# Prompt attentions of a two-layer decoder step: TensorE walks tiles in pairs, value products alternating between the two column halves

### Which function is being tuned?

```python
s = jnp.einsum('btghd,btkgd->btghk', qg, k_sel) * HEAD_DIM ** -0.5      # first layer
p = masked_softmax(s, ...)
o = jnp.einsum('btghk,btkgd->btghd', p, v_sel)
...
o_c = jnp.einsum('btghn,bngd->btghd', p_c, v_cmp)                       # second layer: compressed
o_s = jnp.einsum('btghk,bgtkd->btghd', p_s, v_s)                        # selected
o_w = jnp.einsum('btghs,bsgd->btghd', p_w, vw_span)                     # window
o = g[..., 0:1] * o_c + g[..., 1:2] * o_s + g[..., 2:3] * o_w
```

### What was edited?

PE's loop no longer goes by tiles but by steps. `in_steps` makes a step of each pair of tiles (side 0 and side 1 of a head pair and branch); a short tile is a step by itself. In step n PE computes the scores of the step's tiles, then turns the tiles of step n - 2, then multiplies the values of step n - 3. The value products of a step's two tiles alternate: chunk 0 of side 0, chunk 0 of side 1, chunk 1 of side 0, and so on. The ring of turned tiles grows from three to four; in `c_att` the fourth lies in the table `sin`. On ACT and DVE the order by tiles stays, with the writes of a finished group to `x_hi` and `x_lo` one tile later.

```diff
-TURN_P = 4
-VALUE_P = 6
+TURN_P, TURN_S = 4, 2
+VALUE_P, VALUE_S = 6, 3
+
+def in_steps(tiles):
+    steps = []
+    for j, t in enumerate(tiles):
+        if isinstance(t, Short) or t.side == 0:
+            steps.append([j])
+        else:
+            steps[-1].append(j)
+    return steps
...
-    n_t, n_prob, n_probT = len(tiles), 6, 3
+    n_t, n_prob, n_probT = len(tiles), 6, 4
...
+            probT.append(c.k("sin")[:, 0:NB * P].rearrange("p (k q) -> p k q", k=NB))
...
-                    for i, (lhsT, rhs) in enumerate(products):
-                        last = pe.matmul(out, lhsT, rhs, start=t.first and i == 0,
-                                         stop=t.last and i == len(products) - 1, skip_group_check=True)
-                    last.then_inc(valued, 1)
-
-                for j in range(n_t + VALUE_P):
-                    if j < n_t:
-                        scores(j)
-                    if 0 <= j - TURN_P < n_t:
-                        turn(j - TURN_P)
-                    if j >= VALUE_P:
-                        values(j - VALUE_P)
+                def values(step):
+                    for j in step:
+                        wait_moved(pe, j)
+                    if step[0] in shorts:
+                        return
...
+                    for both in zip(*(products(j) for j in step)):
+                        for out, lhsT, rhs, start, stop, ends in both:
+                            last = pe.matmul(out, lhsT, rhs, start=start, stop=stop, skip_group_check=True)
+                            if ends:
+                                last.then_inc(valued, 1)
+
+                for n in range(len(steps) + VALUE_S):
+                    if n < len(steps):
+                        for j in steps[n]:
+                            scores(j)
+                    if 0 <= n - TURN_S < len(steps):
+                        for j in steps[n - TURN_S]:
+                            turn(j)
+                    if n >= VALUE_S:
+                        values(steps[n - VALUE_S])
...
-                    while done < n_groups and group_end[done] <= j - VALUE_P - 1:
+                    while done < n_groups and group_end[done] <= j - VALUE_P - 2:
                         dve.wait_ge(top, done + 1)
...
-                    while done < n_groups and group_end[done] <= j - VALUE_P:
+                    while done < n_groups and group_end[done] <= j - VALUE_P - 1:
                         act.wait_ge(valued, through(group_end[done]))
```

More of the change, by code:

```diff
@@ L1507, in stage_attend_prompt @@
     top, rest, link, stacked, late_set = sem("top"), sem("rest"), sem("link"), sem("stacked"), sem("late_set")
-    n_t, n_prob, n_probT = len(tiles), 6, 3
+    n_t, n_prob, n_probT = len(tiles), 6, 4
     shorts = [j for j, t in enumerate(tiles) if isinstance(t, Short)]
+    steps = in_steps(tiles)
     group_end = [max(j for j, t in enumerate(tiles) if j not in shorts and t.group == g) for g in range(n_groups)]
@@ L1528, in stage_attend_prompt @@
         prob = [prob_own[:, i, :] for i in range(n_prob - 3)] + [x[:, 0:SEQ] for x in (c.x_sum, c.sq_sum, c.shift)]
-        probT = sb("probT", [P, n_probT, NB, P])
+        own_T = sb("probT", [P, n_probT - len(shorts[0:1]), NB, P])
+        probT = [own_T[:, i, :, :] for i in range(n_probT - len(shorts[0:1]))]
         peak, total, inv = (sb(n, [P, 8]) for n in ("peak", "total", "inv"))
         if shorts:
+            probT.append(c.k("sin")[:, 0:NB * P].rearrange("p (k q) -> p k q", k=NB))
             shortT = c.k("cos")[:, 0:4 * P].rearrange("p (n k q) -> p n k q", n=2, k=2)
@@ L1572, in turn, with products @@
                     last.then_inc(turned, 1)
[L1574 to L1577, removed]
+                def products(j):
                     t = tiles[j]
[L1579 to L1583, removed]
+                    mine = [(lhsT, probT[j % n_probT][:, k, :]) for k, lhsT in t.values]
@@ L1584, in values @@
                     if t.short:
                         n, chunk, lhsT = t.short
-                        products = [(lhsT, shortT[:, n % 2, chunk, :])] + products
-                    for i, (lhsT, rhs) in enumerate(products):
-                        last = pe.matmul(out, lhsT, rhs, start=t.first and i == 0,
-                                         stop=t.last and i == len(products) - 1, skip_group_check=True)
-                    last.then_inc(valued, 1)
-                for j in range(n_t + VALUE_P):
-                    if j < n_t:
-                        scores(j)
-                    if 0 <= j - TURN_P < n_t:
-                        turn(j - TURN_P)
-                    if j >= VALUE_P:
-                        values(j - VALUE_P)
+                        mine = [(lhsT, shortT[:, n % 2, chunk, :])] + mine
@@ new lines, in products @@
+                    return [(OB(t.group)[rows_of(t.side)], lhsT, rhs, t.first and i == 0, t.last and i == len(mine) - 1, i == len(mine) - 1)
+                            for i, (lhsT, rhs) in enumerate(mine)]
+                def values(step):
[3 more added lines that the diff above has]
+                        return
+                    group = tiles[step[0]].group
+                    if group >= 2 and tiles[step[0]].first:
+                        pe.wait_ge(rest, group - 1)
+                        pe.wait_ge(top, group - 1)
+                    for both in zip(*(products(j) for j in step)):
[3 more added lines that the diff above has]
+                                last.then_inc(valued, 1)
@@ L1610, in move @@
                         eng.wait_ge(valued, through(j - n_probT))
-                    dst = probT[:, j % n_probT, 0:t.n_chunk, :]
+                    dst = probT[j % n_probT][:, 0:t.n_chunk, :]
                 copy(dst, TB(j)[:, 0:t.n_chunk * P].rearrange("p (k n) -> p k n", n=P)).then_inc(moved[t.mover], 1)
@@ L1647, in _ @@
                 done = 0
-                for j in range(n_t + VALUE_P + 2):
+                for j in range(n_t + VALUE_P + 4):
                     if j < n_t:
```

### What did one profiled run look like?

The page is one execution under the profiler, slowest core; times in us unless marked ns, Lnnn a source line. Parts: engine busy times, 40 slices in busy tenths (PEclk is TensorE's granted clock), DMA queues, the critical chain, the costliest instruction groups (busy, mean ns, idle before and its releaser), DMA issues. The chain is left out here.

```text
span 1797.7 us, 31467 instructions
## 1 busy us (share of the span) xinstructions
PE 1641.1 (91%) x12463; PEld 1517.0 (84%) x12465; DVE 785.9 (44%) x1492; ACT 642.3 (36%) x1273; POOL 316.1 (18%) x407
## 2 busy tenths in 40 slices
PE   7997498999999899989966899998798999998997
PEld 6997367899999899979956677775598999998996
DVE  3586663533323323355328554443345323332335
ACT  3523462332222212155417655553234222221222
POOL 3600532300000002210034233331051000000210
PEclk9999698899999999989977899999798999999998
DMA  5531002223232232223342130002222232323321
GB/s 160 134 85 50 2 1 83 59 71 93 82 92 83 79 97 81 71 47 83 95 123 72 48 117 24 1 1 66 86 70 63 82 93 82 93 70 97 86 76 50
DMA packets 246154, 132.43 MB, mean 74 GB/s; under 512 B 41077, under 2 KB 243945, under 8 KB 245865
## 3 DMA queue, kind: packets, MB, share of 16 engines
q1 hardware_dynamic: 242184, 124.24, 24.2%
q0 software_dynamic: 3872, 6.91, 1.3%
HBM read 124.81 MB, written 10.43 MB: 75 GB/s over the span
## 5 line engine op out<-in xcount | busy, mean ns | idle before, releaser
L227 PE MATMUL ps<-x_hi,w_hi 128*128 128x272 f32 x2224 | 464.5, 290 | 10.2 <-DVEq L857 4.2
L231 PE MATMUL ps<-x_hi,w_lo 128*128 128x272 f32 x2224 | 462.4, 289 | 0.0
L229 PE MATMUL ps<-x_lo,w_hi 128*128 128x272 f32 x2224 | 460.8, 289 | 0.0
L237 ACT ACTIVATE w_hi<-w_raw 128x1024 fp32r<-128x1024 f32 (+1 forms) x179 | 199.6, 1115 | 581.6 <-PE ps L231 575.6
L244 DVE TENSOR_TENSOR w_lo<-w_raw,w_hi 128x1024 fp32r<-128x1024 f32 (+1 forms) x167 | 223.5, 1338 | 350.0 <-ACT w_hi L237 350.0
L227 PEld LDWEIGHTS ps<-x_hi,w_hi 128*128 128x128 f32 x2224 | 351.8, 189 | 15.4 <-issue 7.1
L229 PEld LDWEIGHTS ps<-x_lo,w_hi 128*128 128x128 f32 x2224 | 351.7, 190 | 0.0
L231 PEld LDWEIGHTS ps<-x_hi,w_lo 128*128 128x128 f32 x2224 | 349.4, 190 | 0.0
L227 PE MATMUL ps<-h_hi,w_hi 128*128 128x272 f32 x704 | 148.5, 293 | 9.6 <-DVEq L1073 9.6
L231 PE MATMUL ps<-h_hi,w_lo 128*128 128x272 f32 x704 | 147.7, 292 | 0.0
L229 PE MATMUL ps<-h_lo,w_hi 128*128 128x272 f32 x704 | 147.1, 291 | 0.0
(11 more groups left out here) (455 smaller groups left out, 2389.5 us busy)
## 6 DMA issues: line engine op xcount, KB each, us to landing
w_raw<-in_ffn_w_gate SPq DMA_DIRECT2D x44, 512.0 KB, 3.6
w_raw<-in_ffn_w_up SPq DMA_DIRECT2D x44, 512.0 KB, 3.7
w_raw<-in_ffn_w_down SPq DMA_DIRECT2D x32, 704.0 KB, 4.3
w_raw<-in_ab_w_in SPq DMA_DIRECT2D x17, 512.0 KB, 4.0
w_raw<-in_c_w_in SPq DMA_DIRECT2D x13, 512.0 KB, 3.6
w_raw<-in_c_w_in SPq DMA_DIRECT2D x16, 256.0 KB, 3.4
w_raw<-in_c_w_out SPq DMA_DIRECT2D x32, 128.0 KB, 2.7
w_raw<-in_ab_w_in SPq DMA_DIRECT2D x10, 256.0 KB, 3.5
```

Of the source, the lines that this page charges most:

```text
L227: pe.matmul(out, c.w_hi[:, slot, k, :], x_hi[:, k0 + k, cols], start=first, stop=False)
L229: pe.matmul(out, c.w_hi[:, slot, k, :], x_lo[:, k0 + k, cols], start=False, stop=False)
L231: last = pe.matmul(out, c.w_lo[:, slot, k, :], x_hi[:, k0 + k, cols], start=False, stop=end)
L237: return act.activation(c.w_hi[:, slot, 0:kt, :], c.w_raw[:, slot, 0:kt, :], ACT.Copy, scale=scale)
```

### How fast was the old version?

| what | us |
|---|---|
| median of 3 runs (1805.31 to 1808.38) | 1805.66 |
| profiled execution: span from first to last instruction | 1797.7 |
| what lies around the span, median less span | 8.0 |
| PE busy in the span (91%) | 1641.1 |
| DVE, ACT, POOL busy | 785.9, 642.3, 316.1 |
| `a_att`, about 214 to 270 us: length | 56 |
| `c_att`, about 1000 to 1236 us: length | 236 |

### Faster or slower?

New time over old: 0.9713, so faster.

The changed kernel takes 1754.86 us (median of 4 runs, 1747.26 to 1757.18) where the kernel before takes 1805.49 in the same series (1798.58 to 1808.38): a ratio of 0.9713, 95% interval 0.9686 to 0.9741, or 50.6 us less. Forecast were 56.4 us less.

What follows compares the result with a forecast made beforehand. PE was taken to bound both stages. Overlap 51.0 and visits 25.6 make 76.6 us, less 3.2 (search), 5 (late work), 11 (short tiles) and 1 (the end): 56.4 us saved, 1749.3 us, range 1736 to 1768.

Steps and rivals of the forecast that it cites:

- The overlap: Value products in `c_att` and `a_att`: the two sides' halves run beside each other, so 464 of 928 cost nothing, 51.0 us.
- the first rival: Value products: halves alternate but run one at a time, so only visits are saved; 1791 us, chance 4%.
- The visits: PE entering and leaving the values, once per step instead of per tile: 80 visits saved at 0.32 us, 25.6 us.
- The late work: Copies and subtractions on ACT and DVE in blocks 0 and 1 of section 0, `c_att`: gives back 5 us.
- The short tiles: PE waits for ACT's and DVE's moves behind seven short tiles, 1.6 us each: gives back 11 us.
- steps around the short tiles: Turns lag three tiles there while ACT moves by four: stalls of 1.2 us before a turn, 0.6 before values.
- `a_att` (about 11 us): The stage `a_att` was to become about 11 us shorter.
- the search of the sample group: First two blocks of `a_att`: DVE's busy time limits what PE can save, giving back 3.2 us.
- No stalls: Rival: ACT and DVE run far enough ahead around short tiles and under the late work; 1733.3 us, chance 15%.
- Lockstep: Rival: PE waits in every step for a move behind an exponential of the same step; slower, 1825 us, chance 3%.
- Stalls twice as large: Rival: stalls of 40.4 us instead of 20.2, as POOL's scaling comes late as well; 1769.5 us, chance 13%.

Runs made afterwards that it cites:

- E1: The changed kernel with a step's value products run side 0 first, then side 1, instead of alternating: 1770.09 us, ratio 0.9815 to the kernel before.
- E3: Against the changed kernel, PE walks tiles again for scores and turns; only values go by alternating pair: 1738.24 us, once more 1741.21 us.
- E5: E3 with the late work moved to blocks 2 and 3 of section 0, subtractions two tiles behind their copies instead of four: 1743.69 us.
- E4: The changed kernel with the late work moved to blocks 2 and 3 of section 0, subtractions two tiles behind their copies instead of four: 1751.84 us.
- E7: E3 with the late work spread over blocks 0 to 3 of section 0, one copy and one subtraction for every 3.75 tiles: 1739.38 us.
- E2: The changed kernel with ACT and DVE moving tiles by PE's steps, PE's loop left as changed: 1742.69 us, ratio 0.9659 to the kernel before.
- E6: The changed kernel with the first score matmul of tiles 8 to 19 of `c_att` issued twice as filler for PE: 1748.49 us.

### Why was the prediction right, and where it was off?

**The overlap (51.0 us) was right.** In the step shown matmuls start every 0.055 us from its first value product to its last (the prediction's 928 products are matmul records, two for each product). The lower bound of 0 and the first rival are out. The 0.055 us also speaks against the rule in the Trainium skill's "TensorE: Matmul & The Clock Gate" ("Part 3: Packing small matmuls — row/col tiling", The mechanism) that weight loads overlap running matmuls only between different row groups, as both halves use all 128 rows. By E1 putting the runs side by side seems worth more than the alternation.

**The visits (0.32 us each) were a little too dear.** With 2 x 0.99, ten products at 0.11 and one visit the prediction had 3.40 us for a step of branch 0, and by the same sum 3.18 for one of branch 1; measured 3.45 and 3.23. In E3, where PE walks tiles, the same stretches take 3.40 and 3.19, as forecast, so the 0.05 us come with the walk in steps. Over the 51 steps behind the first stretch they make an estimated 2.0 to 2.6 us, as the smaller blocks lack 0.04 us a step (in block 2 a pair of tiles took 3.73 us before and a step takes 2.68 on the mean, 1.05 saved of 1.09).

**The late work (5 us) came out in size, but not by its mechanism alone.** The forecast for the stretch to the mask of block 2 is 12.2 saved, less 5 for late work, 1.6 for the one short tile in it, and 2.6 for three steps whose values fall behind that mask (three eighths of 7.0): 3.0. Measured 3.3. E5 against E3 puts the late work at 5.2 in blocks 0 and 1, but together with the second fall of PE's clock, which was not foreseen. In block 1 the fall alone costs 1.8 us (E4), half of the late work alone 1.9 (E7). Whether the late work alone would have cost the 5 us stays open, and that the number came out is to that extent luck.

**The short tiles (11 us) lack a wait.** The mechanism is shown: the waits stand where the forecast had them, and with E2 most of them go and 9.6 us come back. But from block 2 on the prediction's own terms without waits give 52.1 us (in `c_att` 42.2 for the overlap and 64 x 0.32 = 20.5 for visits, less 9.6 of them in the first stretch and 1 at the end); 36.9 were measured. So 15.2 are missing, where the forecast had 9.6 for six short tiles. The list of waits shows only 9.9 of them, because it counts a wait from the modelled end of the matmul ahead. The turn at 1162.94 waits 1.14 us by the list, but starts 1.41 behind the matmul ahead of it (the third of the row at 1161.30), where turns otherwise start 0.11 apart: it costs 1.30. Counted so by starts (against 0.11 from turn to turn, 0.07 from a mask to a turn and 0.20 from a turn to values), the 19 waits from block 2 on cost 12.5 us and the eight that E2 keeps 3.9; the difference is the 8.6 that E2 returns there. Of the 12.5, 9.6 stand at the two places of the forecast, as much as it had (0.6 of that waits for POOL and not for a move). The other 2.9 are a third wait behind each short tile (by the list 0.29 us in block 3, up to 0.4 in block 2), which the prediction's step "steps around the short tiles" lacks. With the 2.0 to 2.6 of the steps, 0.1 to 0.7 of the 15.2 us stay unexplained.

**`a_att` (about 11 us) was right.** Measured 10.0, with the lower clock over its first microseconds (the first score took 0.55 us, before 0.36). In E4, which leaves `a_att` as in the changed kernel and where its first score took 0.36, it lasted 41.0 us, 11.3 less than before. That the search of the sample group gives back the 3.2 us in it was not tested by itself.

**The rivals.** *No stalls*, at 1733, is what E2 and E3 come near to: 1738 to 1743. *Lockstep* is out: from block 2 on, the steps away from the short tiles have no wait. *Stalls twice as large*, at 1769.5, is out by the time and by the waits, 13.0 us by the list in all of `c_att`.

### What carries over to other kernels?

When one engine changes its walk from tiles to groups of tiles, its lag behind the others becomes uneven wherever a group is smaller, and the engines that free its buffers must change their order with it; here that took back 9.6 us of the 49.8 that E2 gains in `c_att`, and one table mended it. Pair only the operations that gain from it (values), and leave the rest in the order that the neighbours follow. Work put on an engine that is idle on the mean still costs time when it stands ahead of something that the bound engine waits for, and a maker and a user of a result that are moved to another place need the distance they had: with two tiles less of it, DVE stood still for 6.6 us in E4.

### What did the runs show of the hardware?

Two column halves that use all 128 rows run beside each other, a matmul every 0.055 us (1175.50 to 1176.32) against 0.11 in one half. Where they stand one behind the other in the program, the second half starts while the first still has three matmuls to start (E1, 1190.34 to 1190.67). Across the halves, then, matmuls do not start in the order of the program.

The granted clock fell a second time about 10 us after it had risen at the start of `c_att`, in the changed kernel, E1, E2, E3 and E4, and 13.6 us after it in E6; not before the change, nor in E5 and E7. In E4 PE had been busy for the whole time ahead of it:

```profile
996.00:1006.00 10.00, 10.00 (x93) 7.70 (x92) 5.57 (x26) 5.18 (x27) 4.13 (x10) 1.00 0.13 39
1006.00:1012.90 6.90, 6.50 (x33) 4.40 (x32) 3.62 (x17) 3.50 (x14) 2.71 (x5) 0.51 0.00 1
```

In E7 PE was less busy over twice that time behind the rise, and the clock stayed at the upper level:

```profile
1006.40:1016.60 10.20, 9.42 (x82) 7.21 (x81) 6.45 (x26) 5.84 (x27) 3.56 (x8) 1.00 0.00 0
1016.60:1026.80 10.20, 8.12 (x72) 6.11 (x72) 8.27 (x31) 8.10 (x31) 5.45 (x10) 1.00 0.01 2
```

So PE's short waits are not what it takes. What sets it stays open. The lower clock at the start of `c_att` also ends at unequal times (9 or 13 us after the first matmul in two executions of E3), and that moves `c_att` by 3 us with nothing changed.
